# One norm with three weight tiles, and one more gate tile ahead of the last local kernels

## What was changed

The first norm has functions of its own: VectorE adds all eight squares (before, the last square went to TensorE by itself in a second round of sums), and the sums take one round. The first spread has the turn of the adaLN rows between its two parts. Weight tile 2 is loaded ahead of the last four adaLN tiles of its block, and joins tiles 0 and 1: its first four k-steps run in a row, the last four with the other two. VectorE's `doubled(4)` and `inverses` move behind the norm and ahead of the inputs, and all three inputs stand together. The load of `ssm_b` moves behind the first half of the norm on ScalarE's queue. Gate tile 1 moves ahead of the last two local kernels, gate tile 2 behind the chunk inputs, and ScalarE evacuates gate 0 ahead of the chunk inputs. The Fourier lines of layer 0 take their banks in another order.

```diff
...
 FOLD_ROWS = ((0, 96), (96, FOLDS))
 FOLD_TWINS = (96, 3 * TWINS - 96)
 FOLD_BANK = ((3, 2), (1, 2))
-LINE_BANKS = (((1, 0), (1, 512), (0, 0), (0, 512)), ((0, 0), (0, 512), (2, 512), (3, 512)))
+LINE_BANKS = (((0, 0), (0, 512), (1, 0), (1, 512)), ((0, 0), (0, 512), (2, 512), (3, 512)))
 EPS = 1e-6
 N_IN, N_GATES, N_BRANCH, N_OUT, QUARTERS = 12, 24, 10, 8, 4
 N_PAIRS = 4
...
 def slots(l):
 
     before, between = 16, 5 - (l == 0)
-    gates = [("gate", k) for k in range(2 - l, N_GATES)]
+    gates = [("gate", k) for k in range(3 - 2 * l, N_GATES)]
     return (gates[:before - 1] + [("y", i) for i in range(3)] + gates[before - 1:before - 1 + between]
             + [("glu", o) for o in range(3)] + gates[before - 1 + between:]
             + [("key", 0), ("query", 0), ("query", 1)])
...
 FIRST_STORES = {15: (("out", 0), ("out", 1)), 16: (("out", 2), ("kernel", 0), ("kernel", 1)),
                 17: (("out", 3), ("out", 4), ("kernel", 2), ("kernel", 3)),
                 18: (("out", 5), ("kernel", 4), ("kernel", 5))}
-IN_PAIRS = ((0, 1, 2, 0, 1, 2, 0, 1, 2, 0, 1, 0), (0, 1, 2, 0, 1, 2, 0, 1, 0, 2, 3, 1))
+IN_PAIRS = ((0, 1, 2, 3, 1, 2, 0, 1, 2, 0, 1, 0), (0, 1, 2, 0, 1, 2, 0, 1, 0, 2, 3, 1))
 FIRST_GATE = (1, 3)
 KEY_SUMS = (3, 0)
 
...
                                 start=False, stop=True, skip_group_check=True)
             ins.then_inc(sq_summed.sem, sq_summed.mark(key))
 
+        def pe_first_sums(pe):
+
+            key = (0, 1)
+            pe.wait_ge(sq_used.sem, sq_used.at((key, KD - 1)))
+            for b in range(TOK // P):
+                ins = pe.matmul(ps[:, norm_pair(key), 2 * b:2 * b + 2], sqa[:, b * P:b * P + P], ones[:, 0:2],
+                                start=True, stop=True, skip_group_check=True)
+            ins.then_inc(sq_summed.sem, sq_summed.mark(key))
+
+        def pe_first_spread(pe):
+
+            key = (0, 1)
+            pe.wait_ge(diag_ready.sem, diag_ready.at(key))
+            pe.matmul(ps[:, norm_pair(key), 0:512], ones[:, :], diag[:, 0:512], start=True, stop=True)
+            pe_turn(pe, 0)
+            pe.matmul(ps[:, norm_pair(key), 512:TOK], ones[:, :], diag[:, 512:TOK], start=True, stop=True).then_inc(
+                rstd_spread.sem, rstd_spread.mark(key))
+
         def pe_norm(pe, key, n):
 
             steps = [8 * i + u for i in ADA_GAPS.get(key, ()) for u in range(8)]
...
         def ada_slot(s):
 
             if s < 8 * ADA_FIRST:
-                return ada_first[s], s // 2
+                return ada_first[s], s
             s -= 8 * ADA_FIRST
             if s < 8 * (ADA_MIXER - ADA_FIRST):
                 return ada_mixer[s % 3], s % 3
...
             i, u = divmod(s, 8)
             sums = ada_home(i)[0]
             w, slot = ada_slot(s)
-            pe.wait_ge(ada_full[slot].sem, ada_full[slot].at(s | 1 if s < 8 * ADA_FIRST else s))
+            pe.wait_ge(ada_full[slot].sem, ada_full[slot].at(s))
             for j in range(4):
                 ins = pe.matmul(sums[32 * j:32 * j + 32], svec[:, u, :], w[:, 256 * j:256 * j + 256],
                                 start=(u == 0), stop=(u == 7))
...
             for i in range(2):
                 wait_w(pe, t0 + i)
             if l == 0:
-                for k, steps in ((0, range(8, 11)), (1, range(11, 14))):
+                for k, steps in ((0, range(8, 11)), (1, range(11, 13)), (2, range(13, 16))):
                     first_tiles(range(2), k)
                     for s in steps:
                         pe_ada(pe, s)
-                pe.wait_ge(hi_ready.sem, hi_ready.at((0, 1, 2)))
+                pe.wait_ge(hi_ready.sem, hi_ready.at((0, 1, 3)))
                 for i in range(2):
-                    high_step(pe, i, i, 2, TOK)
-                pe_ada(pe, 14)
-                pe_ada(pe, 15)
-                pe.wait_ge(lo_ready.sem, lo_ready.at((0, 1, 2)))
+                    high_step(pe, i, i, 3, TOK)
+                pe_turn(pe, 1)
+                pe.wait_ge(lo_ready.sem, lo_ready.at((0, 1, 3)))
                 for i in range(2):
-                    low_step(pe, i, i, 2, TOK)
-                pe_turn(pe, 1)
-                for k in range(3, KD):
-                    first_tiles(range(2), k)
+                    low_step(pe, i, i, 3, TOK)
+                wait_w(pe, 2)
                 pe.wait_ge(ada_ready.sem, ada_ready.at(1))
-                tile(2, 2)
-                pe.wait_ge(in_dve.sem, in_dve.at((0, 0)))
-                tile(3, 0)
+                for k in range(4):
+                    first_tiles((2,), k)
+                for k in range(4, KD):
+                    first_tiles(range(3), k)
+                tile(3, 3)
                 pe.wait_ge(in_dve.sem, in_dve.at((0, 1)))
                 tile(4, 1)
+                pe.wait_ge(in_act.sem, in_act.at((0, 3)))
                 halves(0)
                 pe.wait_ge(in_dve.sem, in_dve.at((0, 2)))
                 tile(5, 2)
                 halves(1)
-                pe.wait_ge(in_act.sem, in_act.at((0, 3)))
+                pe.wait_ge(in_dve.sem, in_dve.at((0, 0)))
                 tile(6, 0)
                 halves(2)
                 pe.wait_ge(in_act.sem, in_act.at((0, 4)))
...
                 pe_kernels(pe, 0, 3)
                 pe.wait_ge(in_act.sem, in_act.at((0, 10)))
                 tile(GATES, FIRST_GATE[0])
+                pe.wait_ge(in_act.sem, in_act.at((0, 11)))
+                tile(gate_tile(1), 0)
                 pe_kernels(pe, 0, 4)
                 pe_kernels(pe, 0, 5)
                 pe.wait_ge(us_in.sem, us_in.at((0, CH - 1)))
...
                 pe.wait_ge(prep_act.sem, prep_act.at((0, "v", 5)))
                 for q in range(1, 6):
                     chunk_inputs(q)
-                pe.wait_ge(in_act.sem, in_act.at((0, 11)))
-                tile(gate_tile(1), 0)
+                pe.wait_ge(g_ready.sem, g_ready.at((0, 0)))
+                tile(gate_tile(2), FIRST_GATE[0])
                 pe.wait_ge(bu_act.sem, bu_act.at((0, 5)))
                 pe.wait_ge(bu_dve.sem, bu_dve.at((0, 5)))
             else:
...
                 pe.wait_ge(sn_root.sem, sn_root.at((l, 1)))
             for b in range(n // P):
                 if l == 0 and b in (0, 2):
-                    pe.wait_ge(g_ready.sem, g_ready.at((0, b // 2)))
+                    pe.wait_ge(g_ready.sem, g_ready.at((0, 1 + b // 2)))
                 if b >= 4:
                     pe.wait_ge(fr_pq.sem, fr_pq.at((l, b - 4)))
                 p, c = LINE_BANKS[l][b % 4]
...
             pe.wait_ge(silu_ready.sem, silu_ready.at(0))
             for s in range(4):
                 pe_ada(pe, s)
-            pe_sums(pe, (0, 1), TOK)
-            pe_ada(pe, 4)
-            pe_ada(pe, 5)
-            pe_spread(pe, (0, 1), TOK)
-            pe_ada(pe, 6)
-            pe_ada(pe, 7)
-            pe_turn(pe, 0)
+            pe_first_sums(pe)
+            for s in range(4, 8):
+                pe_ada(pe, s)
+            pe_first_spread(pe)
             for l in range(DEPTH):
                 pe_layer(pe, l)
 
...
             for step in range(KD // 2, KD):
                 load_ada(step)
             load_w(1)
-            for step in range(KD, 2 * KD):
+            for step in range(KD, KD + 4):
                 load_ada(step)
-            for t in range(2, n_all):
+            load_w(2)
+            for step in range(KD + 4, 2 * KD):
+                load_ada(step)
+            for t in range(3, n_all):
                 load_w(t)
                 for what, c in FIRST_STORES.get(t, ()):
                     (store_outputs if what == "out" else store_kernels)(sp, 0, c)
...
             if l == 0:
                 for k in range(KD // 2):
                     act_hi(act, 0, 1, TOK, k)
+                act.dma_start(s5[0].b_in[:], A["ssm_b"][0]).then_inc(prep_loaded.sem, prep_loaded.mark(0, 16))
                 act_rows(act, 1)
                 for k in range(KD // 2, KD):
                     act_hi(act, 0, 1, TOK, k)
...
             if l == 0:
-                evacuate(3, zkv[:, 0], 0)
+                evacuate(3, zkv[:, 0], IN_PAIRS[0][3])
...
                 act_kernels(act, 0, 3)
                 act_kernels(act, 0, 4)
                 act_kernels(act, 0, 5)
+                gate(0, FIRST_GATE[0])
                 act.wait_ge(c_stored[0].sem, c_stored[0].at((0, 3)))
                 for q in range(6):
                     chunk_inputs(q)
...
             if l == 0:
-                gate(0, FIRST_GATE[0])
                 gate(1, 0)
                 key_root()
+                gate(2, FIRST_GATE[0])
...
         @block.scalar
         def _(act):
             act.dma_start(early[:], A["early"]).then_inc(early_in.sem, early_in.mark(0, 16))
-            act.dma_start(s5[0].b_in[:], A["ssm_b"][0]).then_inc(prep_loaded.sem, prep_loaded.mark(0, 16))
             act.wait_ge(ones_ready.sem, ones_ready.at(1))
             act.activation(sm[:, 0:1], eps_col[:, 0:1], ACT.Silu).then_inc(silu_ready.sem, silu_ready.mark("table"))
```

(27 more changed lines are left out.)

## The computation

```python
ada_lat = silu_c @ ada_w[l] + ada_b[l]
h = rms_norm(x, lp["ln1"]) * (1.0 + sc1) + sh1
z = h @ w_in                      # split into attention, Fourier and S5 columns
a_bar, b_bar = s5_discretize(a_re, a_im, log_step, b_re, b_im)
s_f, s_b = s5_states(zs, a_bar, b_bar, cs_f[:, -1], cs_b[:, 0])
g = jax.nn.sigmoid(h @ lp["w_gate"] + lp["b_gate"])
m = (g_a * (o_attn @ lp["w_br_attn"]) + g_f * (o_f @ lp["w_br_fourier"])
     + g_s * (o_s @ lp["w_br_ssm"]))
```

## Baseline

| | us |
|---|---|
| median of three runs (2168.25 to 2172.53) | 2169.61 |
| the profiled execution, its own time | 2170.0 |
| its span | 2168.1 |
| TensorE busy, whole span | 2125.3 (98%) |
| VectorE busy | 1228.1 (57%) |
| GpSimd busy | 903.7 (42%) |

### Profiler output for the unedited kernel

One profiled execution on the slowest core, in us unless ns is written; L12 is line 12 of the kernel. 1 busy time (PEld: TensorE's weight loads), 2 busy tenths in 40 slices (PEclk: granted clock), 3 DMA queues, 4 the chain that ended last, 5 costly groups with the idle time before them and its releaser, 6 DMA issues.

```text
span 2168.1 us, 30631 instructions
## 1 busy us (share of the span) xinstructions
PE 2125.3 (98%) x12532; PEld 1897.7 (88%) x12532; DVE 1228.1 (57%) x1859; ACT 505.2 (23%) x814; POOL 903.7 (42%) x492
## 2 busy tenths in 40 slices
PE   6999999999999999999999999999999999999998
PEld 4999999877799899999999999888777787888886
DVE  7998981455663546454565424594266757263353
ACT  3115121454300220110201111322265212010010
POOL 2441443200243354444444443455411456766662
PEclk9999999999999999999999999999999999999999
DMA  7363354233553332122233254545310552322331
GB/s 282 100 141 101 116 191 145 88 120 120 199 192 138 133 122 88 59 78 88 78 88 103 92 204 187 120 153 195 127 39 23 197 182 88 107 97 97 97 97 68
DMA packets 105390, 267.80 MB, mean 124 GB/s; under 512 B 22650, under 2 KB 42490, under 8 KB 103470
## 3 DMA queue, kind: packets, MB, share of 16 engines
q1 hardware_dynamic: 68928, 190.87, 25.9%
q10 hardware_dynamic: 36334, 75.07, 10.5%
HBM read 227.56 MB, written 37.88 MB: 122 GB/s over the span
## 4 chain that ended last, share of the span: by engine, by line
PE 89%; DVE 8%; DMA 1%; ACT 1%; issue 1%; SPq 0%; POOL 0%; DVEq 0%; POOLq 0%; ACTq 0%
PE ps L482 67%; PE ps L1062 3%; PE ps L936 2%; PE ps L1076 2%; PE ps L1112 2%; PE ps L600 2%; PE ps L491 2%; DVE t_out L2233 2%; DVE t_in L2233 1%; PE ps L795 1%; PE ps L962 1%; PE ps L974 1%; PE ps L497 1%; PE ps L1009 1%; PE ps L925 1%; DMA ada_first<-in_ada_w 1%
## 5 line engine op out<-in xcount | busy, mean ns | idle before, releaser
L1304 POOL TENSOR_SCALAR whi<-raw 128x1024 fp32r<-128x1024 f32 x244 | 273.5, 1121 | 1212.1 <-PE ps L482 665.3
L1307 POOL TENSOR_TENSOR wlo<-raw,whi 128x1024 fp32r<-128x1024 f32 x244 | 630.7, 2585 | 20.3
L482 PE MATMUL ps<-hh,whi 128*128 128x384 f32 (+1 forms) x1560 | 462.8, 353 | 0.3 <-DVE ada L626 0.3
L482 PE MATMUL ps<-hl,whi 128*128 128x384 f32 (+1 forms) x1560 | 460.0, 351 | 0.0
L482 PE MATMUL ps<-hh,wlo 128*128 128x384 f32 (+1 forms) x1560 | 459.8, 351 | 0.0
L482 PEld LDWEIGHTS ps<-hh,whi 128*128 128x128 f32 x1560 | 283.6, 188 | 21.1 <-ACT mr L1737 1.0
L482 PEld LDWEIGHTS ps<-hl,whi 128*128 128x128 f32 x1560 | 285.3, 188 | 18.6 <-issue 0.2
L482 PEld LDWEIGHTS ps<-hh,wlo 128*128 128x128 f32 x1560 | 285.0, 188 | 18.4
L2166 DVE SCALAR_TENSOR_TENSOR x<-ps,ada,x 128x384 f32<-128x384 f32 (+1 forms) x160 | 80.5, 546 | 335.1 <-PE ps L482 335.0
L482 PE MATMUL ps<-midh,whi 128*128 128x384 f32 (+1 forms) x768 | 231.3, 355 | 1.8 <-DVE midl L2196 1.8
L482 PE MATMUL ps<-midl,whi 128*128 128x384 f32 (+1 forms) x768 | 229.7, 353 | 0.0
(11 more groups left out here) (259 smaller groups left out, 2954.9 us busy)
## 6 DMA issues: line engine op xcount, KB each, us to landing
raw<-in_w_main SPq DMA_DIRECT2D x244, 512.0 KB, 3.3
ada_gap<-in_ada_w SPq DMA_DIRECT2D x40, 512.0 KB, 10.1
ada_mixer<-in_ada_w SPq DMA_DIRECT2D x32, 512.0 KB, 4.0
g_d<-gt ACTq DMA_DIRECT2D x24, 384.0 KB, 2.4
gl<-g_d ACTq DMA_DIRECT2D x8, 1152.0 KB, 6.2
ada_first<-in_ada_w SPq DMA_DIRECT2D x16, 512.0 KB, 15.4
cout_d<-cz SPq DMA_DIRECT2D x12, 512.0 KB, 5.0
cout<-cout_d ACTq DMA_DIRECT2D x6, 1024.0 KB, 9.3
```

Source lines behind the costliest of these rows:

```text
L482: ins = pe.matmul(bank(p, h, a, b), ww[:, w % W_SLOTS, kw * P:(kw + 1) * P], xx[:, kx, a:b], start=(first and i == 0 and j == 0), stop=(la ...
L1304: pool.tensor_scalar(whi[:, u, :], raw[:, u % 2, :], 1.0, 0.0, ALU.mult, ALU.add).then_inc(w_split.sem, 1)
L1307: pool.tensor_tensor(wlo[:, u, :], raw[:, u % 2, :], whi[:, u, :].bitcast(F32), ALU.subtract).then_inc(w_split.sem, 1)
```

## Measured

The edit hardly moved the run time (+0.34%).

The changed kernel takes 2178.7 us (median of eight runs, 2177.25 to 2180.79) against 2169.67 us for the kernel before: a ratio of 1.0034, with a 95% interval from 1.0025 to 1.0042. It is 9.0 us slower, where 5 us of gain were forecast. The profiled execution after is the longest of the eight (2180.79 us, span 2178.9 us), 10.8 us of span above the one before.

A forecast was written before the change was run, and what follows sets the result against it. TensorE was taken to bound the kernel, busy 98% of the span. Gains of 2.7 + 1.0 + 0.98 + 1.35 = 6.0 us, less 1 us for the first table, gave 5 us: 2164.4 us, between 2160 and 2169.5.

The forecast's parts named there:

- The first table: At the first input table's transposes: TensorE 4 to 5 us earlier, VectorE perhaps not quite; 1 us taken off the gain.
- way to a slower kernel: Three tiles release weights together, GpSimd splits back to back, VectorE held, tables about 10 us late: 2175 us; slower, chance 0.10.
- What the extra gate tile hides: Gate tile of 8.37 us ahead of the last local kernel: removes TensorE's 1.35 us wait, hides late tables only in part.
- One round of sums, and the later load of ssm_b: At the start: one round of row sums fewer, 2.7 us; ssm_b moved behind the first weights, about 1 us.
- The wait where the norm resumes: TensorE's 0.98 us wait at the norm's second half goes, with 12.6 us of products per half instead of 8.4.

## Afterwards

### Why the prediction was wrong

The main cause: the three weight tiles that the change joins behind the first norm release their slots at the same moment, GpSimd then splits four tiles without a pause, and VectorE is held through these splits (an instruction of its own beside a split ends only just behind the split). The next split catches its late work for 2.4 us more (3.86 less 1.42), and its first input table is ready at 88.98 us, when TensorE had wanted it at 81.55: TensorE waited 7.58 us and lost another 2.5 us at the half clock behind the wait. With GpSimd's last two of these splits put behind the table, and nothing else touched, the changed kernel took 2168.76 us against 2171.76 us for the kernel before on the same chip, a ratio of 0.9989 (0.9979 to 0.9999) where the change as it stands has 1.0034 (1.0025 to 1.0042). With all four splits cut from 1024 to 64 columns, so that those tiles run on mostly old weights, the table came at 77.05 us and the wait vanished; the same cut made in the kernel before changed nothing (ratio 1.0, 0.999 to 1.0009). With the join of the third tile undone, its load and VectorE's order put back with it, and the rest of the change kept, the kernel took 2168.75 us, ratio 0.999 (0.9981 to 1.0): the loss sits in the join and what came with it, and the rest brings some 2 to 3 us at most, at the edge of the noise.

Step by step:

- **The first table, the step that failed.** The forecast added up 6 us of gains, took TensorE to come to the first table's transposes 4 to 5 us earlier and VectorE "perhaps not quite", and set 1 us aside for it. TensorE came 2.1 us earlier (81.55 against 83.65 us) and VectorE's table 5.4 us later (88.98 against 83.56 us). TensorE waited 7.58 us, and behind the wait ran at the half clock, which cost another 2.5 us (11.95 us from the first to the second transposes, 9.41 before). The forecast had this very mechanism as its way to a slower kernel, with splits back to back and tables late, gave it 2175 us, and took a slower kernel for unlikely (0.10); its sum held nothing of it beyond the 1 us. Two small slips beside it change nothing: 5 us off 2169.61 is 2164.6 and not 2164.4, and the margin at the first table in the kernel before was 0.1 us (83.56 to 83.65) and not 0.2.
- **What the extra gate tile hides.** In the forecast's slower case the gate tile ahead of the last local kernels hid a part. It hid none of the first table's wait, which stands ahead of it. It did remove the 1.35 us wait at the last local kernel, as forecast, but ScalarE now loads a table (1.28 us) and evacuates gate 0 (0.90 us) ahead of its copies of the chunk inputs, and TensorE waits 0.91 us there. Net gain: 0.4 us in place of 1.35.
- **One round of sums, and the later load of ssm_b.** Together they were to bring 3.7 us, with no price set on VectorE's work between the root of the sums and the first normalised rows. The sums did end about 4 us earlier (20.9 against 24.9 us), but the first products start only 1.9 us earlier, and TensorE's wait ahead of them grew from 2.96 to 4.67 us. The reciprocal starts at 22.57 us though the root was ready at 21.2: two small instructions ahead of it take 2.13 us beside the split of tile 0, and 0.40 us in the kernel before, beside none. And the first of VectorE's powers, which stood ahead of the reciprocal before, now stand behind it and take 2.1 us (23.70 to 25.86) on the way to the first rows. The rest of that way is 1.3 us shorter than before, so 2.1 of the 4.0 us are lost there.
- **The wait where the norm resumes.** It went, as forecast, but of its 0.98 us only 0.4 had arrived by the start of tile 3, where the kernel is 2.3 us ahead after 1.9 at the first products. The granted clock was 0.66 of full speed from 30 to 40 us, 0.83 before. Three profiled executions with the join (the changed kernel, and the same with short or with later splits) start tile 3 at 64.55 to 65.38 us, the one with the join undone at 65.75: the join gives 0.4 to 1.2 us there, about what was forecast, and costs far more at the first table.

These steps sum to the measured delay up to the key projections: 2.3 us early at tile 3, 5.5 us late at the first transposes, 8.0 behind the half clock, then 1.35 off and 0.91 on, which is 7.6 us, as the trace has it. The profiled execution, the longest of the eight, is another 3.2 us later at its end. TensorE's waits behind the key projections add up to 12.2 us, against 11.8 before, so it is hardly a wait; but the granted clock was 0.91 in four stretches of 20 us (from 737.7, 1297.7, 1577.7 and 1797.7 us), and at the same distance from the key projections before it was 0.83 in the first and 1.00 in the others. By an estimate from these stretches (20 us times what the clock lacked of 1.00) that is 7.2 us of clock lost against 3.4, which is enough for the 3.2. Why the clock fell there no run shows. The join also gives VectorE its inputs later, at 67 us; that alone makes no wait, since with the splits cut short the table was still 4 us ahead of TensorE.

The Trainium skill's page "SBUF — State Buffer", section "SBUF: two separate sides", states that a VectorE instruction in a two-port mode, or one with two SBUF inputs against a GpSimd instruction that reads SBUF, contends with GpSimd for a shared pair of ports, and that whichever starts first keeps the pair for the whole instruction while the other blocks. The traces agree, in the changed kernel: a VectorE instruction with two inputs of 128 x 384, 0.56 us beside no split, took 2.63 us beside a GpSimd split instruction of 2.57 us and ended 0.4 us behind it, and a small copy of 0.35 us took 2.43 and ended 0.2 us behind its split.

### What to carry to other kernels

A step that frees several buffers at once starts a burst on whatever engine refills them. Look at what else that engine's burst slows: here the four splits were done by 79.9 us, and TensorE took up the third of these tiles only at 102 us, yet VectorE took 22.06 us with them for what took 10.33 with short ones, just ahead of a table that TensorE waits for; 2.4 of the 11.7 us between fell to the next split, which meets VectorE's work only because that was already late. When the margin between two engines is 0.1 us, as it was at the first table, read how much of the other engine's stretch is held, and order the refill behind the work that is wanted first; here one wait on GpSimd, which held two of the four splits back until the table was made, took the ratio from 1.0034 to 0.9989.

### What was not expected of the hardware

- What a held instruction on VectorE loses depended on the split beside it, not on its own size: a copy of 64 x 384 elements took 2.43 us beside a split and 0.35 us beside none, a two-input instruction of 128 x 384 took 2.63 and 0.56, and one of 128 x 512 took 2.78 and 0.69. Each lost 2.1 us beside a `wlo` instruction of 2.57 to 2.72 us that had begun up to 0.5 us ahead of it.
- An idle stretch of TensorE cost more than its length: behind 7.58 us of waiting, the granted clock was 0.50 from 88 to 94 us and 0.92 in the next six, and 2.5 us more were lost; behind the wait of 0.94 us in the run with the two splits moved, it stayed at 1.00.
